# Later operand loads and a wider spread of the residual loads in the down stage of a two-layer decoder step

**Profile.** One profiled execution on the slowest core, in us unless ns is written; L12 is line 12 of the kernel. 1 busy time (PEld: TensorE's weight loads), 2 busy tenths in 40 slices (PEclk: granted clock), 3 DMA queues, 4 the chain that ended last, 5 costly groups with the idle time before them and its releaser, 6 DMA issues. The chain is left out here.

```text
span 1256.9 us, 19062 instructions; the slowest of 8 cores (1222.1 to 1256.9 us)
## 1 busy us (share of the span) xinstructions
PE 1168.8 (93%) x7798; PEld 1073.3 (85%) x7798; DVE 780.4 (62%) x1206; ACT 426.6 (34%) x634; POOL 323.3 (26%) x308
## 2 busy tenths in 40 slices
PE   7999999999999999999999999988789787699996
PEld 6999899999999999997678877788656657699996
DVE  2889956765666566646456758976424315889854
ACT  1443323222222222223433333334223413455551
POOL 0563123423232324220000000055444230222230
PEclk8999999999999999999899899998889978788889
DMA  9241065435642563278975664023632113568850
GB/s 263 65 143 60 17 210 184 134 99 164 193 123 87 177 193 109 89 223 243 313 243 168 212 199 144 20 95 102 216 88 76 34 51 105 197 214 253 252 170 18
DMA packets 106327, 186.77 MB, mean 149 GB/s; under 512 B 9136, under 2 KB 58696, under 8 KB 103416
## 3 DMA queue, kind: packets, MB, share of 16 engines
q1 hardware_dynamic: 102656, 175.06, 45.2%
q0 software_dynamic: 3584, 10.49, 2.8%
HBM read 147.73 MB, written 38.34 MB: 148 GB/s over the span
## 5 line engine op out<-in xcount | busy, mean ns | idle before, releaser
L213 PE MATMUL ps<-split 128*128 128x262 f32 (+6 forms) x1652 | 525.5, 318 | 11.2 <-DVE split L206 7.7
L215 PE MATMUL ps<-split 128*128 128x262 f32 (+6 forms) x1652 | 522.1, 316 | 0.0
L214 PE MATMUL ps<-split 128*128 128x262 f32 (+6 forms) x1652 | 521.6, 316 | 0.0
L213 PEld LDWEIGHTS ps<-split 128*128 128x128 f32 x1652 | 328.0, 199 | 28.9 <-DVE split L206 9.1
L214 PEld LDWEIGHTS ps<-split 128*128 128x128 f32 x1652 | 328.0, 199 | 12.9
L215 PEld LDWEIGHTS ps<-split 128*128 128x128 f32 x1652 | 327.6, 198 | 13.3
L201 ACT ACTIVATE split<-plain 128x1024 fp32r<-128x1024 f32 (+5 forms) x176 | 173.2, 995 | 327.8 <-PE ps L215 90.7
L206 DVE TENSOR_TENSOR split<-plain,split 128x1024 fp32r<-128x1024 f32 (+4 forms) x175 | 205.1, 1184 | 95.5 <-ACT split L201 94.5
L2318 PE MATMUL ps<-late,late 128*128 128x260 f32 x608 | 164.2, 305 | 9.1 <-DVE late L206 4.8
L2319 PE MATMUL ps<-late,late 128*128 128x260 f32 x608 | 161.5, 301 | 0.0
L2318 PEld LDWEIGHTS ps<-late,late 128*128 128x128 f32 x608 | 129.2, 213 | 11.1 <-issue 6.1
(11 more groups left out here) (231 smaller groups left out, 1415.4 us busy)
## 6 DMA issues: line engine op xcount, KB each, us to landing
late<-in_stream SPq DMA_DIRECT2D x86, 512.0 KB, 4.8
plain<-h_ops SPq DMA_DIRECT2D x77, 256.0 KB, 4.2
plain<-w_gate SPq DMA_DIRECT2D x22, 512.0 KB, 5.3
plain<-w_up SPq DMA_DIRECT2D x22, 512.0 KB, 5.2
h_ops<-plain SPq DMA_DIRECT2D x11, 1024.0 KB, 10.7
plain<-w_down SPq DMA_DIRECT2D x11, 1024.0 KB
d_ops<-plain SPq DMA_DIRECT2D x11, 1024.0 KB, 11.3
plain<-d_ops SPq DMA_DIRECT2D x44, 256.0 KB, 4.1
```

The lines of the kernel that those rows point to most:

```text
L213: pe.matmul(out, still[0], moving[0], start=start, stop=False)
L214: pe.matmul(out, still[0], moving[1], start=False, stop=False)
L215: return pe.matmul(out, still[1], moving[0], start=False, stop=stop)
```

**Timings so far.**

- time before, median of 3 runs: 1248.08 us (1237.55 to 1319.47)
- profiled execution, slowest core: span 1256.9 us, granted clock 0.910
- median of the dies in it: 1254.8 and 1225.6 us, clock 0.911 and 0.917
- TensorE, matmuls: busy 1168.8 us, 93%
- VectorE, ScalarE, GpSimd: busy 780.4, 426.6, 323.3 us
- DMA queue of SyncE: 175.06 MB, 45.2% of 16 engines' span
- operand loads, h_ops and d_ops: 256 KB each, 4.2 and 4.1 us median from issue to landing
- operand loads issued: from 550.3 to 785.5 us
- residual loads issued: 8, from 593.2 to 629.5 us

**Task.**

```python
def _swiglu(x, w_gate, w_up, w_down):
    return (jax.nn.silu(x @ w_gate) * (x @ w_up)) @ w_down

for l in range(DEPTH):                       # 2 layers
    if l < N_A_LAYERS:
        h = _pool_mixer(x, hist, pool_w[l], pool_scale[l])
    else:
        ...                                  # shared latent, latent attention over it and the cache
    x = _layer_norm(ALPHA * x + h, ln_g[l, 0], ln_b[l, 0])
    x = _layer_norm(ALPHA * x + _swiglu(x, w_gate[l], w_up[l], w_down[l]), ln_g[l, 1], ln_b[l, 1])
```

**Modification.** An operand load with q > 8 first waits until TensorE is through with operand q - 9. The eight residual loads follow operands 9, 12, 15, 18, 22, 26, 30 and 34, where they followed 13, 15, ... 27. The additions of the first product's copy come in the turns 34, 39 and 40, where they came in 33, 34 and 35. The load of the norm's gain and bias, which waits for the last of these, follows operand 49, where it followed 46.

```diff
--- before.py
+++ after.py
@@ -783,7 +783,9 @@
 STATS_AT, SCALE_AT, APPLY_AT = {0: 0, 1: 1, 3: 2, 5: 3}, {1: 0, 3: 1, 5: 2, 7: 3}, {2: 0, 4: 1, 6: 2}
 SHIFTED = (4, 5, 6)
 POOL_HALVES = ((4, 0), (4, 1), (5, 0), (5, 1), (6, 1))
-KEPT_AT = {13 + 2 * t: t for t in range(8)}
+KEPT_AT = {q: t for t, q in enumerate((9, 12, 15, 18, 22, 26, 30, 34))}
+LOADED_AHEAD = 8
+ADD_FIRST_AT = {34: 1, 39: 2, 40: 3}
 
 
 class Ffn:
@@ -984,6 +986,8 @@
             sp.wait_ge(*self.at("w_lo", self.w_ops + q - EARLY_RAW + 1))
         else:
             sp.wait_ge(*self.at("w_lo", self.w_ops))
+        if q > LOADED_AHEAD:
+            self.wait_used(sp, q - LOADED_AHEAD - 1)
         if q == 0:
             sp.wait_ge(*self.at("a_out", 48 * (steps - 1)))
         if q == 2 * EARLY_RAW:
@@ -1038,7 +1042,7 @@
                 self.load_operands(sp, q)
                 if q in KEPT_AT:
                     self.load_rows(sp, KEPT_AT[q])
-                if q == 4 * self.steps + 2:
+                if q == 4 * self.steps + 5:
                     sp.wait_ge(*self.at("unit_taken", FIRST_ADDED + 3))
                     sp_load_gain(sp, k, self.ph, self.layer, 1)
                 if q in LATENT_LOADS:
@@ -1724,8 +1728,8 @@
                     self.dve_take_tail(dve, 0, chain)
                 if q == 2 * steps + 1:
                     self.dve_add_first(dve, 0)
-                if 3 * steps <= q < 3 * steps + 3:
-                    self.dve_add_first(dve, 1 + q - 3 * steps)
+                if q in ADD_FIRST_AT:
+                    self.dve_add_first(dve, ADD_FIRST_AT[q])
                 if n == 4 and p < half:
                     self.dve_half_stats(dve, p, 0, chain)
                 if n == 5 and p in SCALE_AT:
```

**Forecast.** The prediction took TensorE to bound the kernel: 3.1 us of stall removed less 1 us of new stalls, about 2 us gained from 1248.08, gave 1246 us, with a range of 1234 to 1258 us.

**Outcome.** Change in run time: +1.8%.

The changed kernel takes 1264.35 us (median of 5 runs, 1262.34 to 1291.40) against 1245.27 us for the kernel before (5 runs). The ratio is 1.018, with a 95% interval of 1.0108 to 1.0253: it is slower, by about 22 us; whether by more than 2% the interval leaves open.

The account below looks back on a forecast made before the run.

Parts of the forecast that it names:

- the term of 0 to 2 us: New TensorE stalls at the closings of the later products, where VectorE's bank takings are tight: 0 to 2 us, an estimate.
- the claim that the change reaches nothing else: From 575 to 640 us, the profile shows no other idle time of TensorE that the change reaches; no size given.
- TensorE bounds the stage and the operands stay early: First FFN's down stage: TensorE is busy in nearly every slice, and operands stay early by some 20 us.
- An operand takes TensorE 3.67 us: First FFN's down stage: TensorE works off 77 operands at 3.67 us each, so eight operands are about 29 us.
- The price is order: Splits wait out their loads, so copies and bank takings queued behind them on ScalarE and VectorE come about 4 us later.
- the other side: Loads take 9 us, late splits delay takings at five closings by 2 to 3 us each; 1260 us, no own chance given.
- The stall of 3.1 us behind the copy of the first product: Between 575 and 640 us: copy ready some 7 us after operand 8, needed at about 9, so 3.1 us go.
- A stall costs its own length: In the sum, the copy's stall counted as 3.1 us, with no term for slower matmuls after a stop.

**Why the prediction was wrong.**

The prediction was 1246 us, about 2 us gained, with 0.94 on a difference within 2%; the measured ratio was 1.018 and the time 1264.35 us, outside the range of 1234 to 1258. Two steps failed: the term of 0 to 2 us for work that comes late behind a split, which measured about 13 us, and the claim that the change reaches nothing else, which left out some 7 us of a blocked load queue.

**The main cause is the wait for operand q - 9, which puts the latency of each load in front of its split.** A split may start when TensorE is done with operand q - 9; with the change the load starts only then, and what ScalarE and VectorE do behind the split comes late. Put into the kernel before by itself, this wait raised the time from 1241.6 to 1254.7 us. The same wait on operand q - 12, which gives a load three operands more (an operand takes TensorE 3.2 us at the start of the stage, 597.16 less 593.93), ran at 1238.2 us against 1237.4. The down stage, from its first tail matmul to the first matmul of the next product, took 252.3 us with the one and 238.8 with the other, 13.5 us less. The second cause is the load of gain and bias behind operand 49, which waits for an addition put off to turn 40 and holds all later loads: the new places of residual loads, additions and gain load without the new wait cost 0.67% (0.19 to 1.14%), about 8 us, and the residual places alone nothing (ratio 1.0002). With everything changed but the gain load behind operand 52 the stage took 251.3 us, no more than with the wait alone, so the additions' new turns cost nothing by themselves. In the stage 13.5 us for the wait, 7.2 for additions and gain load and 1.2 for the residual places make 21.9, against 20.2 found for the whole change.

Point by point:

- *TensorE bounds the stage and the operands stay early.* Right. After the change TensorE's waits in the stage have none for the split of an operand; its stops of 3 us and more were for a bank not yet emptied or before a transpose.
- *An operand takes TensorE 3.67 us.* This was read where the matmuls of the kernel before were 0.26 us apart. In the changed kernel they were 0.23 apart and an operand took 3.2 us, so every margin counted in operands was an eighth shorter: eight operands are 26 us, not 29.
- *The price is order, since copies and takings queued behind a split come about 4 us later.* The mechanism was right and mis-sized. The prediction put 0 to 2 us on it. With the wait alone, TensorE's idle time in the stage is 8.6 us more than with the wait three operands further back (14.2 against 5.6): 3.2 to 4.9 us before a transpose of normalised rows, 2.0 to 3.9 where VectorE empties (takes) the banks of product 3, the rest in smaller pieces; 8.3 us more at the half clock (13.3 against 5.0), half of it lost, make up the 13 us. The normalisation's part was named only in the way to the other side, whose 12 us came near.
- *The stall of 3.1 us behind the copy of the first product goes.* Wrong in direction: 6.1 us. The copy was to be ready some 7 us after operand 8 was done and needed at 9. TensorE was done with operand 8 at about 594.4 us (its last matmul starts at 594.17) and stopped at 602.3, 8 us later, and the copy began at 607.80, 13 us later. Of that, 3.5 us passed before the load of operand 17 was issued, at 597.88, as soon as the split of operand 12 (596.62 to 597.85) had freed its raw buffer, and 8.9 us more until its split at 606.83, where the count had 5 for a landing. So it was not the new wait that held this load, but the backlog of loads. With residual loads after operands 9, 12 and 15, three of them, not two, are ahead of operand 17's load; those places alone gave 5.1 to 6.9 us of stall, against 3.3 to 5.5 with the wait on q - 12 alone and 1.8 to 4.1 in the profile of the kernel before, whose matmuls were slower there. This miss is small in time: the residual places alone showed no difference in the total.
- *The profile shows nothing else that the change reaches.* This is the step that missed the 9.0 us stall. The sum held no term for the queue itself. The load of gain and bias waits for an addition of VectorE, and the queue issues in order. In the kernel before the queue stood still for 8.1 us and TensorE did not stop for it, because loads ran ahead. In the changed kernel it stood still for 6.0 us (699.15 to 705.12) with no lead left, and VectorE, behind a split whose load came late, emptied product 3's first bank 9.0 us too late. With the gain load after operand 52 this stall was 1.9 to 3.9 us over the cores, against 8.2 to 10.5, and the stage 7.7 us shorter. The page "DMA: Bandwidth & Descriptors" of the Trainium skill, section "Anatomy of one DMA — SWDGE (gpsimd) path", says that DMA engines don't wait on semaphores and that any such wait happens on the issuing sequencer before dispatch; the gap of 6.0 us in SyncE's issues agrees.
- *A stall costs its own length.* Implied in the sum, and too little. After the stop of 6.1 us at the copy the matmuls were 0.43 us apart until 614.56 us, then 0.23: 6.1 us at the half clock (608.43 to 614.56), half of it lost. In the stage the changed kernel spent 12.5 us so, against 5.0 in the kernel with the wait on q - 12 alone. The page "TensorE: Matmul & The Clock Gate" of the Trainium skill, section "What's actually happening", gives 1.2 GHz for the engine when idle and 2.4 GHz when busy; the steps of 0.43 us behind a stop and 0.23 us otherwise are near that ratio.
- *The other side, 1260 us by late splits at five closings.* Nearest to the truth, but with the wrong places: one closing (product 3), the copy and a transpose carry it; the takings of products 2 and 4 cost 0.2 to 2.2 us in the changed kernel where they appear.

The profiles of the changed kernel and the kernel before understate the loss: their stages differ by 14.1 us (259.0 less 244.9), since the profiled kernel before ran 620 to 640 us at a granted clock of 0.86 and the changed one at 1.00.

**What to carry to other kernels.**

When a load and its first consumer wait for the same event, the load's latency lies in that consumer's program order: ask what stands behind the consumer, not only whether the operand is in time. Here three operands of lead decided 13 us, while TensorE never stopped for an operand. A load that waits for another engine's work holds every load behind it in its queue, so such a wait must be placed where the work is already done, or where the lead covers the distance in turns.

**What the runs showed of the hardware that was not expected.**

- The granted clock of the profiled kernel before was 0.86 from 620 to 640 us with TensorE never idle, with 81 matmuls in these 20 us; the changed kernel and the one with the wait on q - 12 alone had 88 and 89 in the same window, at 1.00. Near 597 us the matmuls of the kernel before were an even 0.26 us apart (596.84, 597.11, 597.37), between the 0.23 and 0.43 seen elsewhere. Why it happened is open: the runs don't separate the state of the chip from the load.
- A stall of TensorE behind the copy that was some 2 us longer (5.1 to 6.9 us, against 3.3 to 5.5) did not show in the total of the kernel with the residual places alone (ratio 1.0002, 0.9953 to 1.0052). Its stage was only 1.2 us longer.
